# The first three tiles of a decoder layer in sequence, their sums of squares on VectorE

## What was changed

The order of the first gates becomes tile 0, tile 1, tile 2. The squares of tiles 0 and 1 are added on VectorE, in two parts between the gates of the tile before. x times the gain is made by ScalarE for tiles 0 and 1, each row right after its square, and by VectorE, between the gates of tile 1, for tile 2. The memory's squares move behind the convolution's copies, its adds from GpSimd to VectorE, its scale and its normalised rows behind the gates of tile 3; the second half of w_out is issued after the first pooling windows. On the queues w_in's second part is issued at once, x's second tile waits for w_in's first part, and the later parts of w_in wait in other places.

```diff
-GATES = [(0, 0), (0, 1), (1, 0), (1, 1), (0, 2), (1, 2), (0, 3), (1, 3)] + [(t, j) for t in (2, 3, 4) for j in range(4)]
+GATES = [(t, j) for t in range(5) for j in range(4)]
 def adder(key):
-    if key in (("n1", 0), ("n1", 1)):
-        return "sums"
-    return "addg" if key == ("mem", 0) or key == ("n3", 2) or key[0] == "n2" and key[1] else "addv"
+    return "addg" if key == ("n3", 2) or key[0] == "n2" and key[1] else "addv"
...
# TensorE
             def norm_sum(key):
-                if adder(key) == "sums":
-                    for k in range(8):
-                        e.wait_ge(*S.at("sq", *key, k))
-                        e.matmul(out=bank(b)[:, 0:n], lhsT=onesf, rhs=sq[:, k % 2, 0:n], start=(k == 0), stop=(k == 7)).then_inc(
-                            *S.up("sums", *key, k))
-                    return
                 e.wait_ge(*S.at(adder(key), *key, 7))
...
-            norm_sum(("n1", 0))
-            w_in_pair(0, 0)
-            w_in_pair(0, 1)
-            norm_sum(("n1", 1))
-            w_in_pair(1, 0)
-            w_in_pair(1, 1)
-            for j in (2, 3):
-                w_in_pair(0, j)
-                w_in_pair(1, j)
-            for j in range(4):
-                w_in_pair(2, j)
-                if j == 2:
-                    norm_sum(("n1", 2))
+            for t in range(3):
+                for j in range(4):
+                    w_in_pair(t, j)
+                    if j == (1, 1, 2)[t]:
+                        norm_sum(("n1", t))
             w_in_a(0)
             w_in_a(1)
             norm_sum(("n1", 3))
             conv(0)
-            norm_sum(("mem", 0))
             for j in range(4):
                 w_in_pair(3, j)
                 if j == 1:
                     ln_sums(0)
                     ln_sums(1)
+            norm_sum(("mem", 0))
             w_in_a(2)
...
# ScalarE
             def squares(key, k0, k1, ready):
                     e.activation(out=sq[:, k % 2, 0:n], in_=src[:, k, c0:c0 + n], func=AF.Square).then_inc(*S.up("sq", *key, k))
+                    if key in (("n1", 0), ("n1", 1)):
+                        e.activation(out=H[:, k, c0:c0 + n], in_=X[:, k, c0:c0 + n], func=AF.Copy, scale=col(C_GMIX + k)
+                                     ).then_inc(*S.up("h_late", key[1], k))
...
             squares(("n1", 0), 0, 8, [("x0",)])
             norm_rstd(("n1", 0))
-            squares(("n1", 1), 0, 8, [("x1",)])
             sigmoid(0, 0)
+            sigmoid(0, 1)
+            squares(("n1", 1), 0, 4, [("x1",)])
+            sigmoid(0, 2)
+            squares(("n1", 1), 4, 8, [])
+            sigmoid(0, 3)
             norm_rstd(("n1", 1))
-            sigmoid(0, 1)
-            for i in range(2, 8):
-                sigmoid(*GATES[i])
+            sigmoid(1, 0)
+            sigmoid(1, 1)
             squares(("n1", 2), 0, 4, [("x2a",)])
+            sigmoid(1, 2)
             e.wait_ge(*S.at("x2b"))
             squares(("n1", 2), 4, 8, [])
+            sigmoid(1, 3)
             norm_rstd(("n1", 2))
...
-            squares(("mem", 0), 0, 8, [("mem",)])
             conv_copy(0)
-            norm_rstd(("mem", 0))
             conv_sample()
             ln_squares(0)
             ln_squares(1)
+            squares(("mem", 0), 0, 8, [("mem",)])
             sigmoid(3, 0)
...
             sigmoid(3, 3)
+            norm_rstd(("mem", 0))
             conv_copy(1, (0, 1))
...
# VectorE
-            h_late(0)
-            h_late(1)
+            chunk_adds(e, S, ("n1", 0), 1, 8)
             gate(0, 0)
-            for i in range(1, 8):
-                gate(*GATES[i])
-                glu(*GATES[i - 1])
-            glu(1, 3)
-            h_late(2)
-            chunk_adds(e, S, ("n1", 2), 1, 8)
-            gate(2, 0)
-            gate(2, 1)
-            glu(2, 0)
-            chunk_adds(e, S, ("n1", 3), 1, 4)
-            gate(2, 2)
-            glu(2, 1)
-            chunk_adds(e, S, ("n1", 3), 4, 8)
-            gate(2, 3)
-            glu(2, 2)
-            glu(2, 3)
+            for t in range(3):
+                gate(t, 1)
+                glu(t, 0)
+                if t == 1:
+                    h_late(range(4))
+                chunk_adds(e, S, ("n1", t + 1), 1, 4)
+                gate(t, 2)
+                glu(t, 1)
+                if t == 1:
+                    h_late(range(4, 8))
+                chunk_adds(e, S, ("n1", t + 1), 4, 8)
+                gate(t, 3)
+                glu(t, 2)
+                glu(t, 3)
+                if t < 2:
+                    gate(t + 1, 0)
             a_late(0)
             a_late(1)
             h1(3)
-            norm_rows(("mem", 0), C_GMEM, lambda k: mnt[:, k // 2, k % 2, :], src=mem)
+            chunk_adds(e, S, ("mem", 0), 1, 8)
             glu(3, 0)
...
             glu(3, 3)
+            norm_rows(("mem", 0), C_GMEM, lambda k: mnt[:, k // 2, k % 2, :], src=mem)
             a_late(2)
...
# GpSimd
             load_w_in(0)
+            load_w_in(1)
...
-            e.wait_ge(*S.at("x0"))
-            load_w_in(1)
             e.wait_ge(*S.at("w_in0"))
             load_w_in(2)
             e.wait_ge(*S.at("w_in1"))
             load_w_in(3)
+            e.wait_ge(*S.at("w_in2"))
+            load_w_in(4)
             e.wait_ge(*S.at("w_in3"))
-            load_w_in(4)
             load_w_in(5)
-            sample_conv()
-            adds(("mem", 0), 1, 8)
             e.wait_ge(*S.at("w_in5"))
             e.dma_start(out=wmap, in_=wmap_d).then_inc(*S.dma("wmap"))
             e.dma_start(out=idb, in_=id_d).then_inc(*S.dma("idb"))
             e.dma_start(out=w_out[:, 0:4], in_=w_out_d[:, 0:4]).then_inc(*S.dma("w_out0"))
+            sample_conv()
             sample_windows()
             pooled_sample()
+            windows(0)
+            a_halo(1)
             e.wait_ge(*S.at("h", "mem", 0, 7))
             e.dma_start(out=w_out[:, 4:8], in_=w_out_d[:, 4:8]).then_inc(*S.dma("w_out1"))
-            windows(0)
-            a_halo(1)
             windows(1)
...
# SyncE's DMA queue
             load_x(0)
-            e.wait_ge(*S.at("x0"))
+            e.wait_ge(*S.at("w_in0"))
             load_x(1)
             e.wait_ge(*S.at("w_in1"))
             load_x_halves(2)
-            e.wait_ge(*S.at("x2b"))
+            e.wait_ge(*S.at("x2a"))
+            load_x_halves(3)
             e.dma_start(out=sc[:, :, 0:30, :], in_=sc_d).then_inc(*S.dma("sc"))
-            load_x_halves(3)
             shifted(0)
             e.wait_ge(*S.at("w_in5"))
             e.dma_start(out=mem, in_=mem_d).then_inc(*S.dma("mem"))
```

More of the change, by code:

```diff
@@ L160, in acc_before @@
 def acc_before(key):
-    before = [k for k in NORMS[:NORMS.index(key)] if acc_of(k) == acc_of(key) and adder(k) != "sums"]
+    before = [k for k in NORMS[:NORMS.index(key)] if acc_of(k) == acc_of(key)]
     return before[-1] if before else None
@@ L370, in w_in_pair @@
                     if j == 0:
-                        e.wait_ge(*S.at("h", "n1", t, k))
+                        e.wait_ge(*(S.at("h_late2" if t == 2 else "h_late", t, k) if late(t) else S.at("h", "n1", t, k)))
                     i = e.matmul(out=bank(b)[:, 0:n], lhsT=w_in[:, 2 * j, k, :], rhs=rhs[k], start=(k == 0), stop=(k == 7))
@@ L711, in squares @@
                     if k >= 2:
-                        e.wait_ge(*S.at(adder(key), *key, k - 2 if adder(key) == "sums" else max(k - 2, 1)))
+                        e.wait_ge(*S.at(adder(key), *key, max(k - 2, 1)))
                     elif key in NORM_BEFORE:
@@ L723, in norm_rstd @@
                         s = s.rearrange("p (i x) -> p i x", i=2)
[L724 to L727, removed]
+                e.wait_ge(*S.at("sum", *key))
                 e.activation(out=r, in_=s, func=AF.Ln, scale=1.0 / D, bias=epsc).then_inc(
@@ L1025, in norm_rows, with h_late @@
                         *S.up("h", *key, k))
[L1027 to L1033, removed]
+            def h_late(ks):
+                c0, n = TILES[2]
+                for k in ks:
+                    if k % 4 == 0:
                         e.wait_ge(*S.at("x2%s" % "ab"[k // 4]))
                     e.tensor_scalar(out=H[:, k, c0:c0 + n], in0=X[:, k, c0:c0 + n], scalar1=col(C_GMIX + k), scalar2=None,
-                                    op0=ALU.mult).then_inc(*S.up("h", "n1", t, k))
+                                    op0=ALU.mult).then_inc(*S.up("h_late2", 2, k))
             def by_scale(t, out, src):
```

## The program it belongs to

```python
def layer(x, ...):
    h = rmsnorm(x, g_mix)
    u = h @ w_in                                   # 1024 -> 512 (a) + 512 (val) + 512 (gate)
    a, val, gate = split(u)
    glu = val * jax.nn.sigmoid(gate)
    ya = pool_mixer(concat(pool_hist, a), ...)     # means over trailing windows, minus the token
    yb = conv_mixer(concat(conv_hist, glu), ...)   # depthwise conv of width 31, LayerNorm, silu
    x = x + jnp.concatenate([ya, yb], axis=-1) @ w_out
    x = x + cross_attn(rmsnorm(x, g_attn), k, v, w_q, w_o)   # k, v from rmsnorm(mem, g_mem)
    h = rmsnorm(x, g_ffn)
    return x + (jax.nn.silu(h @ w_gate) * (h @ w_up)) @ w_down
```

## Where the time went without the edit

| what | us |
|---|---|
| median of 3 runs (1004.56 to 1105.66) | 1005.67 |
| the profiled execution's own time | 1003.3 |
| its span on the slowest core, core 7 | 1001.8 |
| spans of the eight cores | 986.4 to 1001.8 |
| busy: TensorE | 878.4 (88%) |
| busy: VectorE | 489.2 (49%) |
| busy: ScalarE | 346.0 (35%) |
| busy: GpSimd | 201.9 (20%) |

### Profiler output for the unedited kernel

The page is one execution under the profiler, slowest core; times in us unless marked ns, Lnnn a source line. Parts: engine busy times, 40 slices in busy tenths (PEclk is TensorE's granted clock), DMA queues, the critical chain, the costliest instruction groups (busy, mean ns, idle before and its releaser), DMA issues.

```text
span 1001.8 us, 15684 instructions; the slowest of 8 cores (986.4 to 1001.8 us)
## 1 busy us (share of the span) xinstructions
PE 878.4 (88%) x5358; PEld 468.6 (47%) x5358; DVE 489.2 (49%) x902; ACT 346.0 (35%) x670; POOL 201.9 (20%) x242
## 2 busy tenths in 40 slices
PE   3877688799898599998989898999999999999973
PEld 2524235244555244444434357544485447644552
DVE  2457554636856275464555343233332334346666
ACT  2434674637435175455223222110111110123343
POOL 1060877635404134301001100100001000000000
PEclk9878799899899689999999999999999999999977
DMA  6892917093479722447636780520005300002222
GB/s 130 183 262 78 142 27 173 1 146 53 85 146 165 153 43 39 79 74 123 112 58 109 120 155 1 99 59 2 1 1 97 63 1 1 2 1 85 84 85 87
DMA packets 35612, 83.16 MB, mean 83 GB/s; under 512 B 3664, under 2 KB 20304, under 8 KB 34640
## 3 DMA queue, kind: packets, MB, share of 16 engines
q0 software_dynamic: 10368, 49.98, 28.7%
q1 hardware_dynamic: 25168, 32.20, 13.6%
HBM read 111.13 MB, written 12.12 MB: 123 GB/s over the span
## 4 chain that ended last, share of the span: by engine, by line
PE 66%; DVE 11%; DMA 8%; ACT 7%; issue 5%; POOL 2%; DVEq 0%; SPq 0%; ACTq 0%; POOLq 0%
PE ps L338 60%; DMA arena<-x 4%; DVE arena L1023 3%; DVE arena L1013 2%; DMA v_out<-arena 2%; PE ps L372 2%; POOL arena L1013 2%; ACT arena L715 1%; ACT arena L834 1%; PE ps L351 1%; DVE arena L1175 1%; ACT L728 1%; PE ps L407 1%; DMA arena<-ck 1%; DVE arena L1043 1%
## 5 line engine op out<-in xcount | busy, mean ns | idle before, releaser
L338 PE MATMUL ps<-arena 128*128 128x512 bf16 (+3 forms) x4184 | 762.9, 344 | 38.3 <-DVE arena L1112 11.2
L338 PEld LDWEIGHTS ps<-arena 128*128 128x128 bf16 x4184 | 405.5, 100 | 385.8 <-issue 80.7
L1332 DVE TENSOR_TENSOR arena<-ps,arena 128x512 bf16<-128x512 f32 (+1 forms) x110 | 64.3, 587 | 212.5 <-PE ps L338 189.5
L965 ACT ACTIVATE arena<-ps 128x512 f32<-128x512 f32 (+1 forms) x110 | 56.1, 513 | 316.5 <-PE ps L338 314.7
L715 ACT ACTIVATE arena<-arena 128x512 f32<-128x512 f32 (+2 forms) x160 | 83.9, 553 | 102.0 <-DVE arena L1013 46.1
L1167 DVE TENSOR_TENSOR arena<-arena,ps 128x512 f32<-128x512 f32 (+1 forms) x160 | 91.5, 583 | 53.2 <-PE ps L338 50.1
L1023 DVE SCALAR_TENSOR_TENSOR arena<-arena 128x512 bf16<-128x512 f32 (+4 forms) x104 | 67.2, 713 | 21.9 <-ACT arena L731 21.9
L1013 DVE TENSOR_TENSOR arena<-arena 128x512 f32<-128x512 f32 (+1 forms) x91 | 60.4, 664 | 35.1 <-ACT arena L715 25.9
L1013 POOL TENSOR_TENSOR arena<-arena 128x512 f32<-128x512 f32 (+1 forms) x35 | 42.9, 1226 | 70.8 <-ACT arena L715 58.3
L372 PE MATMUL ps<-arena 128*128 128x512 bf16 (+1 forms) x160 | 40.4, 393 | 18.9 <-DVE arena L1112 7.0
L1435 POOL TENSOR_TENSOR arena<-arena 128x526 f32<-128x526 f32 (+3 forms) x40 | 46.9, 1171 | 39.4 <-ACT arena L752 30.9
(11 more groups left out here) (121 smaller groups left out, 493.2 us busy)
## 6 DMA issues: line engine op xcount, KB each, us to landing
arena<-w_ffn POOLq DMA_DIRECT2D x22, 768.0 KB, 12.9
arena<-arena SPq DMA_DIRECT2D x32, 270.0 KB, 12.1
arena<-ck POOLq DMA_DIRECT2D x16, 512.0 KB, 6.7
arena<-cv POOLq DMA_DIRECT2D x16, 512.0 KB, 6.4
y<-arena SPq DMA_DIRECT2D x6, 1024.0 KB, 4.2
arena<-x SPq DMA_DIRECT2D x4, 1024.0 KB, 14.7
arena<-w_in POOLq DMA_DIRECT2D x6, 512.0 KB, 11.6
arena<-x SPq DMA_DIRECT2D x2, 1056.0 KB, 14.2
```

The costliest lines, as they stand in the source:

```text
L338: ins = e.matmul(out=out, lhsT=l, rhs=r, start=(i == 0), stop=(i == n - 1))
L965: e.activation(out=fsg[:, i_step % 2, 0:n], in_=bank(B_("silu", bk, t, j))[:, 0:n], func=AF.Silu).then_inc(*S.up("silu", bk, t, j))
L1332: e.tensor_tensor(out=inter[i_tile % 2][:, j, 0:n], in0=bank(B_("inter", bk, t, j))[:, 0:n], in1=fsg[:, i_step % 2, 0:n], op=ALU.mult).the ...
```

## Forecast, written ahead of the run

It took the first 200 us as bound by late inputs, not TensorE; 18.2 us won, less 4.4 for the memory's normalisation and 4 for w_out's load, leaves 9.8 us: 996 us against 1005.67, range 984 to 1007 us.

## Measured

Change in run time: +1.4%.

The changed kernel takes 1019.72 us in the median (1019.58 to 1020.78), against 1005.67 before: a ratio of 1.0142, 95% interval 1.0122 to 1.0162. It is slower by some 14 us. The spans of the changed kernel's eight cores are 995.6 to 1018.2 us (986.4 to 1001.8 before).

What follows compares the result with a forecast made beforehand.

Steps and rivals of the forecast that it cites:

- the 18.2 us that the prediction added up: First 200 us, TensorE: total of waits and sums expected to go: 7.7, 2.64, 2.97 and 4.84 us.
- the earlier load takes the 2.64 us: Start of the kernel: TensorE's 2.64 us wait for the second part of w_in goes, as it loads earlier.
- the sums of tile 1 leave its path: 7.7 us: TensorE's fp32 sums of tile 1's squares, 6.67 us plus 1.03 us waiting, go, being made and added elsewhere during tile 0.
- the products by the gain ... the 2.97 us: TensorE's 2.97 us wait for tile 2's rows goes, with tile 2's gain products made between gates.
- the memory's later place the 4.84 us: TensorE's 4.84 us wait for the memory's squares, added on GpSimd, goes when the memory's work moves later.
- the 4.4 us estimated for the memory's rows: VectorE, before releasing x's last tile's load: the memory's normalisation now stands ahead, half the width, costing 4.4 us.
- the 4 us for w_out's second half loading beside it: Load of x's last tile: w_out's second half now loads beside it and may cost some 4 us more.
- tile 0 gains nothing: Tile 0's start: ScalarE makes squares and rows alternately, about as long as the sums took, so no gain.
- the 6.01 us for tile 2's gates: TensorE's 6.01 us wait for tile 2's gates stays, since tile 2's sum keeps its place among the banks.
- The sentence on the slow side: Slower case, chance 0.03: the two loads queue fully while VectorE keeps tile 2 as late as before, giving 1021 us.
- its queueing of the two late loads: Loads of x's last tile and w_out's second half queueing fully would add 15.14 us to the chain.

## Review

### Why the prediction was wrong

It said 996 us, faster by some 10; the kernel takes 1019.72 us, slower by 1.42% (1.22% to 1.62%). About two thirds of the loss come from two causes together, and this is shown: with both put back the kernel takes 1008.46 us, 0.49% over the one before (0.23% to 0.75%). One is that the second part of w_in and x's second tile, and behind them further loads, are issued while x's first tile is still being loaded. The other is that the memory's squares and rows stand in ScalarE's and VectorE's streams around the gates of tile 3. How the two thirds divide is not shown. With the loads alone put back it is 1.07% (0.18% to 1.95%), with the memory alone 1.13% (0.83% to 1.43%), and both intervals reach that of the changed kernel. Only the loads' part is clear in time, and only with the memory already back (from 1.13% to 0.49%); that of the memory rests on the trace, where of 19.3 us of lateness behind all that the change touches 6.8 us went with the memory put back, and 4.4 us with the loads.

Three moments are used below, each a mean over the eight cores: x's first tile landing, the product on TensorE that sums tile 2's squares (tile 2's sum), and the one for the single-token samples, behind all that the change touches (the samples' sum). Of the 18.2 us that the prediction added up, 13.3 us were to be won ahead of tile 2's sum. It came at 75.9 us instead of 66.1: x's first tile was 7.8 us late, and from there on to tile 2's sum the changed kernel took 54.3 us where the one before took 52.3. So nothing of the 13.3 us arrived.

The step that failed first: "the earlier load takes the 2.64 us". The wait for w_in's second part is indeed gone on every core. But the transfers share the same DMA engines, and x's first tile, for which all engines wait, landed at 22.29 instead of 13.67 us on the slowest core (means 21.6 and 13.7). With w_in's second part and x's second tile issued only once x's first tile had landed, it landed at 14.4 us in the mean. The sum counted a wait that an earlier transfer ends and not the transfer that it delays. The Trainium skill, "DMA: Bandwidth & Descriptors", section "Issuing engines are not separate DMA queues", says that transfers started from different engines run on the same 16 engines and interleave. This trace agrees: x went through SyncE's queue and w_in through GpSimd's, and x came some 8 us later in the mean.

The second: "the sums of tile 1 leave its path: 7.7 us". The fp32 sums, eight products that added the squares on TensorE, left it, but the rows for its products had been ready earlier on VectorE, while now ScalarE makes each row after its square, one every 0.72 us. TensorE takes them one by one for both tiles, and the groups of eight behind took up to 1.96 us, where 1.06 is usual. Besides, it now waited 5.4 us for gates of tiles 0 and 1 on every core, where it had been 1.7; the prediction had put no growth of that wait into its sum. The granted clock and busy time of TensorE in four stretches after (columns: stretch, its length, busy us and instructions of each engine, granted clock, DMA share, GB/s):

```profile
24.00:30.00 6.00, 2.73 (x8) 0.84 (x9) 3.04 (x7) 5.55 (x16) 1.06 (x2) 1.00 0.99 236
30.00:36.00 6.00, 6.00 (x32) 4.19 (x32) 0.00 (x0) 0.28 (x1) 0.00 (x0) 1.00 0.99 209
...
42.00:46.70 4.70, 2.01 (x6) 0.59 (x7) 3.49 (x10) 3.86 (x11) 0.00 (x0) 0.50 1.05 189
46.70:53.00 6.30, 6.30 (x34) 4.43 (x34) 1.88 (x7) 0.87 (x2) 0.00 (x0) 0.60 0.95 205
```

And before, the fp32 sums and the products right behind them:

```profile
15.50:22.50 7.00, 6.95 (x16) 4.04 (x17) 0.42 (x2) 2.73 (x7) 0.00 (x0) 1.00 0.78 141
22.50:25.00 2.50, 2.04 (x18) 1.47 (x15) 0.00 (x0) 0.90 (x2) 0.00 (x0) 1.00 0.94 175
```

Before, TensorE was busy with the sums for 6.95 of 7 us, and its clock stood at 1.00, that is 2.4 GHz, in the products behind. After, it waited 2.08 us for a gate just ahead of tile 1's rows and was busy for 2.01 of 4.70 us around them; the clock stood at 0.50 there, that is 1.2 GHz, and at 0.60 in the mean of the groups behind. Whether the wait or the rows brought it down is not separated. For tile 0 the record shows 1.00, though the durations are those of the half speed. The Trainium skill, "TensorE: Matmul & The Clock Gate", section "What's actually happening", says that the array's clock is halved when it has been idle and rises with sustained work. The trace agrees for tile 1; for tile 0 only the durations do (1.96 against 1.06 us). With seven useless products put into the gaps between the rows of each of the two tiles, the groups behind tile 0's rows took 1.06 us and tile 2's sum came 4.3 us earlier, but the time did not improve measurably (1.43% over the kernel before).

The third: "the products by the gain ... the 2.97 us". Between the gates of tile 1 VectorE has gates, products and adds in one stream, and TensorE waited 3.71 us for the second half of the rows on the slowest core. In the mean of the cores all its waits for tile 2's rows were 3.2 us where they had been 4.2: about 1 us was won instead of 2.97.

The fourth: "the memory's later place the 4.84 us". That wait went, but a larger one came. ScalarE now makes the memory's squares behind the LayerNorm's squares, and the adds on VectorE hold them up: 6.6 us ahead of the sigmoid of tile 3, which held back TensorE for 8.94 us where it had been 2.70. The sum took the memory's work off one wait without asking what it would stand in front of at its new place. With the memory's part put back, the wait is 2.45 us.

Right were the 4.4 us estimated for the memory's rows ahead of the load of x's last tile (3.25 us measured) and the 4 us for w_out's second half loading beside it (19.21 against 15.14 us on the slowest core; 18.7 against 13.0 in the mean). Right too was that tile 0 gains nothing, though the slow groups behind its rows were not foreseen, and that the 6.01 us for tile 2's gates stay. The sentence on the slow side named 1021 us, close to the measured time, but by luck: its queueing of the two late loads would add 15 us, and they added 4 to 6.

What stays open. A third of the loss, 0.49%, is still there with loads and memory back, and putting the order of tiles 0 and 1 back on top changes nothing that can be measured (0.54%, 0.32% to 0.76%). So the sequence itself, in the name of the change, is not shown to cost anything, nor to give anything. The rest lies in what was then still changed: squares added on VectorE, rows by ScalarE, tile 2's gain products between gates, or the order of the later loads. Which of them was not separated; the useless products that undo the slow groups were tried only with everything else changed. Nor was it followed up why a kernel that is 19.3 us late at the samples' sum, in the mean of its cores, ends only 13.1 us late (mean spans 1006.4 and 993.3): some of the lateness is made up later, and so it was in every kernel tried, by 1.0 to 8.3 us.

### What to carry to other kernels

When a load is issued earlier, find the transfer that the first engine waits for and ask what its share of the DMA engines becomes; here the earlier loads that removed a wait of 2.6 us cost some 8 us on the transfer that everything starts with. When a step is moved to take it out of one engine's wait, list what it stands in front of in each in-order stream at its new place, and which semaphore is ahead of it there. A wait that is on the chain of one engine is worth its length only if no other input comes as late: here a wait for w_in of 9.2 us, cut to 2.7 by another order of the tiles, left the time as it was.

### What the runs showed of the hardware that was not expected

The fp32 sums of squares that the change took off TensorE had kept it fast. With them the two groups of eight products right behind took 1.06 us each. With the sums gone and single products arriving every 0.72 us, the groups behind took 1.96 us, and seven useless products of 128 columns in the gaps brought the groups behind tile 0's rows back to 1.06 us; behind tile 1's rows the first still took 1.97 us. The granted clock in the records did not show the first of these stretches (1.00 while the groups took 1.96 us), so durations of equal groups are worth comparing beside it.
